# Gate and up products of three feed-forward parts in pairs of PSUM banks, a bank's neighbour handed out next, one modulation eviction a step earlier

**Profiler page.** The page is one execution under the profiler, slowest core; times in us unless marked ns, Lnnn a source line. Parts: engine busy times, 40 slices in busy tenths (PEclk is TensorE's granted clock), DMA queues, the critical chain, the costliest instruction groups (busy, mean ns, idle before and its releaser), DMA issues.

```text
span 1641.1 us, 25527 instructions
## 1 busy us (share of the span) xinstructions
PE 1610.2 (98%) x10737; PEld 1438.7 (88%) x10737; DVE 985.5 (60%) x1664; ACT 827.2 (50%) x1191; POOL 149.2 (9%) x141
## 2 busy tenths in 40 slices
PE   7999999999999999999999999999999999989997
PEld 6888899987889989998899999889888888789986
DVE  5686744445645575446665666567747876654554
ACT  4565543443569854444454464444545546354442
POOL 1220010100002200111001100001000000001100
PEclk9999999999999999999999999999999999999999
DMA  9756866777663355556555576598572564575552
GB/s 322 248 193 231 269 215 225 245 247 245 223 207 105 127 188 185 180 190 219 182 180 177 183 151 185 178 193 167 137 153 70 130 173 164 180 251 169 185 195 77
DMA packets 224417, 309.46 MB, mean 189 GB/s; under 512 B 5004, under 2 KB 146720, under 8 KB 224304
## 3 DMA queue, kind: packets, MB, share of 16 engines
q1 hardware_dynamic: 222208, 301.55, 60.3%
q0 software_dynamic: 1664, 5.84, 1.1%
q10 hardware_dynamic: 432, 0.45, 0.1%
HBM read 306.77 MB, written 1.05 MB: 188 GB/s over the span
## 4 chain that ended last, share of the span: by engine, by line
PE 89%; DVE 6%; ACT 3%; issue 1%; DMA 0%; ACTq 0%; DVEq 0%
PE ps L144 86%; PE ps L147 2%; DVE wl L157 2%; DVE SM L167 1%; DVE MT L167 1%; ACT L153 1%; ACT wh L153 1%; ACT SA L153 1%; DVE X L167 0%; ACT FT L153 0%; DVE MT L164 0%; DMA X<-in_x_dram 0%; DVE SM L163 0%; DVE SA L167 0%; ACT YF L153 0%
## 5 line engine op out<-in xcount | busy, mean ns | idle before, releaser
L157 DVE TENSOR_TENSOR wl<-raw,wh 128x1024 fp32r<-128x1024 f32 x498 | 607.8, 1260 | 406.8 <-ACT wh L153 406.1
L153 ACT ACTIVATE wh<-raw 128x1024 fp32r<-128x1024 f32 x498 | 501.9, 1053 | 232.1 <-PE ps L144 117.7
L144 PE MATMUL ps<-XTH,wh 128*128 128x256 f32 x1792 | 510.8, 285 | 2.7 <-issue 1.9
L144 PE MATMUL ps<-XTH,wl 128*128 128x256 f32 x1792 | 502.8, 281 | 0.6 <-DVE wl L157 0.6
L144 PE MATMUL ps<-XTL,wh 128*128 128x256 f32 x1792 | 502.7, 281 | 0.0
L144 PEld LDWEIGHTS ps<-XTH,wh 128*128 128x128 f32 x1792 | 338.2, 189 | 15.5 <-issue 7.9
L144 PEld LDWEIGHTS ps<-XTL,wh 128*128 128x128 f32 x1792 | 338.2, 189 | 2.8 <-issue 2.4
L144 PEld LDWEIGHTS ps<-XTH,wl 128*128 128x128 f32 x1792 | 338.1, 189 | 0.8 <-DVE wl L157 0.8
L144 PE MATMUL ps<-wh,XTH 128*128 128x512 f32 x352 | 143.0, 406 | 0.0
L144 PE MATMUL ps<-wl,XTH 128*128 128x512 f32 x352 | 139.0, 395 | 0.0
L144 PE MATMUL ps<-wh,XTL 128*128 128x512 f32 x352 | 138.9, 395 | 0.0
(11 more groups left out here) (295 smaller groups left out, 1976.7 us busy)
## 6 DMA issues: line engine op xcount, KB each, us to landing
raw<-in_w_ffn_in_dram SPq DMA_DIRECT2D x66, 1024.0 KB, 5.1
raw<-in_ffn_w_gate_up_dram SPq DMA_DIRECT2D x44, 1024.0 KB, 5.1
raw<-in_w_in_dram SPq DMA_DIRECT2D x40, 1024.0 KB, 8.5
raw<-in_w_ada_dram SPq DMA_DIRECT2D x36, 1024.0 KB, 5.9
raw<-in_w_ffn_out_dram SPq DMA_DIRECT2D x30, 1024.0 KB, 5.1
raw<-in_ffn_w_down_dram SPq DMA_DIRECT2D x20, 1024.0 KB, 5.1
raw<-in_a_w_qkv_dram SPq DMA_DIRECT2D x12, 1024.0 KB, 7.2
raw<-in_kv_w_dram SPq DMA_DIRECT2D x8, 1024.0 KB, 6.1
```

The costliest lines, as they stand in the source:

```text
L144: return NOTHING if self.e is None else self.e.matmul(o, l, r, start=start, stop=stop, skip_group_check=skip)
L153: return self.e.activation(o, i, fn, bias=bias, scale=scale)
L157: return NOTHING if self.e is None else self.e.tensor_tensor(o, a, b, f)
```

**Old kernel.**

| | before |
|---|---|
| median of 3 runs | 1644.69 us (1641.92 to 1645.13) |
| profiled execution | 1642.95 us |
| its span | 1641.1 us |
| TensorE matmul busy | 1610.2 us (98%), 10737 matmuls |
| TensorE weight load busy | 1438.7 us (88%) |
| VectorE busy | 985.5 us (60%) |
| ScalarE busy | 827.2 us (50%) |
| GpSimd busy | 149.2 us (9%) |
| DMA | 309.46 MB, mean 189 GB/s |

**Task.**

```python
D_MODEL, SEQ, D_FF = 1024, 256, 2816

def swiglu(h, w_gate_up, w_down):                       # parts f0 and f1
    gate, up = jnp.split(h @ w_gate_up, 2, axis=-1)
    return (jax.nn.silu(gate) * up) @ w_down

def ffn_sublayer(h, shift, scale, gate, g, w_in, w_out):  # parts e, context and l
    hn = modulate(rmsnorm(h, g), shift, scale)
    a, b = jnp.split(hn @ w_in, 2, axis=-1)
    y = (jax.nn.silu(a) * b) @ w_out
    return h + 0.5 * gate[:, None, :] * y

mods = jnp.split(jax.nn.silu(c) @ w_ada + b_ada, 9, axis=-1)   # the modulation
```

**Change tried.**

`XTH` and `XTL` become the two planes of one tensor `XT`, and the PSUM banks become four pairs of neighbours. In parts f0, f1 and l a product takes a pair: its first 128 features go to one bank and its last 128 to the other, where one matmul of 512 columns streams `XTH` and `XTL` past one load of `wh`, into the two halves of the bank; `wl` with `XTH` is added to the first half as before. VectorE adds the two halves of each bank with a reduction (`pair_sums`, 1024 sums' inputs to 512 outputs for each partition) for the gate and again for the up product; silu now works in place on `SG`, and the multiplication takes both operands from SBUF. `take` prefers the neighbour of the bank handed out last when it is among the first three of the free list, in all stages. The last modulation eviction (`evict(17)` on ScalarE) moves to the step before.

```diff
--- before.py
+++ after.py
@@ -235,8 +235,8 @@
         AB = fixed("AB", [P, 40])
         fixed.o += 32
         xt0 = fixed.o
-        XTH = fixed("XTH", [P, 8, T], F32R)
-        XTL = fixed("XTL", [P, 8, T], F32R)
+        XT = fixed("XT", [P, 2, 8, T], F32R)
+        XTH, XTL = XT[:, 0, :, :], XT[:, 1, :, :]
         C = fixed("C", [P, CK])
         SM = fixed("SM", [P, 248])
         MT = [fixed(f"MT{i}", [P, 512]) for i in range(2)]
@@ -314,7 +314,8 @@
         WST = g_("WST", [P, 4, P])
         WS = g_("WS", [P, 4, P])
 
-        PS = [ctx.enter_context(nc.psum_tensor(f"ps{i}", [P, 512], F32)) for i in range(8)]
+        PP = [ctx.enter_context(nc.psum_tensor(f"ps{i}", [P, 2, 512], F32)) for i in range(4)]
+        PS = [PP[i // 2][:, i % 2, :] for i in range(8)]
 
         every = []
 
@@ -361,6 +362,9 @@
 
         def ps(*key):
             return PS[BANK.get(key, 0)]
+
+        def pair_sums(*key):
+            return PP[BANK.get(key, 0) // 2][:, :, :].rearrange("p f (z t) -> p f t z", z=2)
 
         def done(*key):
             return consumed.at(GROUP.get(key, 0))
@@ -404,6 +408,7 @@
         B_STEPS = (0, "t", 1, "t", "t", 2, "t", "t", 3, "t", "t", "t", "t", "t")
         ctx_groups = ((0, 8), (8, 16), (16, 22))
         wqkv, win = I["a_w_qkv"][0], I["w_in_2"][0]
+        PAIRED = ("f0", "f1", "l")
         GATE_DVE, GATE_PE = (4, 10), (8, 14)
         SIDE = [0, 1, 0, 0, 0, 0, 0, 1, 1, 0, 0, 0, 0, 0]
         I32 = mybir.dt.int32
@@ -416,16 +421,31 @@
 
         def tensor_program(pe):
             free = [(i, ()) for i in range(8)]
-            pieces, subs, ready_pieces, ready_subs = [0], [0], [0], [0]
+            pieces, subs, ready_pieces, ready_subs, latest = [0], [0], [0], [0], [0]
             used, booked = set(), {}
             steps = []
 
             def take(*key):
-                b, frees = free.pop(0)
+                near = [i for i, (b, _) in enumerate(free[:3]) if b == latest[0] ^ 1]
+                b, frees = free.pop(near[0] if near else 0)
+                latest[0] = b
                 for sig, what in frees:
                     pe.wait_ge(*sig.at(*what))
                 BANK[key] = b
                 return PS[b]
+
+            def take_pair(*key):
+                order = {b: i + 8 * any(sig is a_small for sig, _ in frees) for i, (b, frees) in enumerate(free)}
+                _, b = min((max(order[b], order[b + 1]), b) for b in (0, 2, 4, 6) if b in order and b + 1 in order)
+                for z, frees in free:
+                    for sig, what in frees if z // 2 == b // 2 else ():
+                        pe.wait_ge(*sig.at(*what))
+                free[:] = [f for f in free if f[0] // 2 != b // 2]
+                BANK[key] = b
+                return PP[b // 2]
+
+            def give_pair(key, sig, *what):
+                free.extend((BANK[key] + z, ((sig, what),)) for z in range(2))
 
             def give(key, sig, *what):
                 free.append((BANK[key], ((sig, what),)))
@@ -505,6 +525,28 @@
                 GROUP[key] = gs[-1]
                 look_ahead()
 
+            def paired(key, wt, n0, XX, ready):
+                o = take_pair(*key)
+                _, gs = booked.pop(key, None) or piece(wsrc(wt, 0, 8, n0, 256), 8, 256)
+                for f in range(2):
+                    both = o[:, f, :].rearrange("p (z t) -> p z t", z=2)
+                    for i, g in enumerate(gs):
+                        hh = WH[g % NHL][:, :].rearrange("p (k n) -> p k n", k=4)
+                        ll = rest_half(g).rearrange("p (k n) -> p k n", k=4)
+                        for kk in range(4):
+                            k = 4 * i + kk
+                            a, b = hh[:, kk, f * P:f * P + P], ll[:, kk, f * P:f * P + P]
+                            pe.wait_ge(*ready(k))
+                            pe.wait_ge(*cast.at(g))
+                            pe.mm(both, a, XX[:, :, k, :], k == 0, k == 7, True)
+                            pe.wait_ge(*rest.at(g))
+                            m = pe.mm(o[:, f, 0:T], b, XX[:, 0, k, :], False, k == 7, True)
+                        if f == 1:
+                            m.then_inc(*consumed.up(g))
+                            used.add(g)
+                GROUP[key] = gs[-1]
+                look_ahead()
+
             def moving(key, wt, row, n, kts, o, XH, XL, nk, ready):
                 _, gs = piece(wsrc(wt, row + kts[0], len(kts), n, 512), len(kts), 512)
                 last = kts[-1] == nk - 1
@@ -570,6 +612,15 @@
                     yield 0
                     stationary((name, "u", c), w_in, DFF + 256 * c, XH, XL, ready)
                     give((name, "u", c), v_out, name, c)
+                    yield 0
+
+            def hidden_paired(name, w_in, XX, ready):
+                for c in range(11):
+                    paired((name, "g", c), w_in, 256 * c, XX, ready)
+                    give_pair((name, "g", c), v_out, name, "gs", c)
+                    yield 0
+                    paired((name, "u", c), w_in, DFF + 256 * c, XX, ready)
+                    give_pair((name, "u", c), v_out, name, "us", c)
                     yield 0
 
             def gate_row(name, half):
@@ -733,7 +784,7 @@
                 n = f"f{layer}"
                 to_halves(n, blocks_of(YF), normed_ready("n" + n))
                 yield "gap", 1
-                for _ in hidden(n, I["ffn_w_gate_up"][layer], XTH, XTL, half_ready(n), range(11)):
+                for _ in hidden_paired(n, I["ffn_w_gate_up"][layer], XT, half_ready(n)):
                     yield 0 if layer else ("side", "gates")
                 for q, _ in enumerate(rows(n + "d", I["ffn_w_down"][layer], 0, HTH, HTL, NF, hidden_ready(n))):
                     yield "ctx" if layer and q == 3 else 0
@@ -753,7 +804,9 @@
                 held[0] = False
                 yield ("gap", 1) if first else None
                 own_first[0] = False
-                for q, _ in enumerate(hidden(n, w_in, XTH, XTL, half_ready(n), range(11))):
+                steps_of = hidden(n, w_in, XTH, XTL, half_ready(n), range(11)) if first else hidden_paired(
+                    n, w_in, XT, half_ready(n))
+                for q, _ in enumerate(steps_of):
                     if q in GATE_PE:
                         gate_row("g" + n, GATE_PE.index(q))
                     yield ("side", "conv") if first else ("last", 1) if q in (2, 4) else 0
@@ -1237,10 +1290,14 @@
 
             def hidden(name, SGt, temps, H, pairs, h0):
                 for c in pairs:
-                    act.wait_ge(*done(name, "g", c))
+                    if name in PAIRED:
+                        act.wait_ge(*v_out.at(name, "gs", c))
+                    else:
+                        act.wait_ge(*done(name, "g", c))
                     if c > pairs[0]:
                         act.wait_ge(*v_out.at(name, c - 1))
-                    act.act(SGt[:, :], ps(name, "g", c)[:, :], ACT.Silu).then_inc(*a_out.up(name, "sg", c))
+                    gate = SGt if name in PAIRED else ps(name, "g", c)
+                    act.act(SGt[:, :], gate[:, :], ACT.Silu).then_inc(*a_out.up(name, "sg", c))
                     yield
                     act.wait_ge(*v_out.at(name, c))
                     act.act(H[:, 2 * c - h0:2 * c - h0 + 2, :], two(temps[c % 2][:, :]), ACT.Copy).then_inc(
@@ -1622,8 +1679,8 @@
                     yield
                     yield
                 yield
-                yield
                 evict(17)
+                yield
                 yield
 
             def context():
@@ -1757,6 +1814,21 @@
                     if c >= pairs[0] + 2:
                         dve.wait_ge(*g_out.at(name, "hl", c - 2))
                     dve.tt(temps[c % 2][:, :], ps(name, "u", c)[:, :], SGt[:, :], ALU.mult).then_inc(*v_out.up(name, c))
+                    yield
+
+            def hidden_paired(name, SGt, temps):
+                for c in range(11):
+                    tm = temps[c % 2][:, :]
+                    dve.wait_ge(*done(name, "g", c))
+                    dve.red(two(SGt[:, :]), pair_sums(name, "g", c), ALU.add).then_inc(*v_out.up(name, "gs", c))
+                    yield
+                    dve.wait_ge(*done(name, "u", c))
+                    if c >= 2:
+                        dve.wait_ge(*g_out.at(name, "hl", c - 2))
+                    dve.red(two(tm), pair_sums(name, "u", c), ALU.add).then_inc(*v_out.up(name, "us", c))
+                    dve.wait_ge(*v_out.at(name, "us", c))
+                    dve.wait_ge(*a_out.at(name, "sg", c))
+                    dve.tt(tm, tm, SGt[:, :], ALU.mult).then_inc(*v_out.up(name, c))
                     yield
 
             def gated(name, G, gname, x, temps):
@@ -2084,7 +2156,7 @@
                 yield
                 to_halves(n, XTH, XTL, gain("ffn_pre_g", 8 * layer))
                 yield
-                yield from hidden(n, SG[0], MT, range(11))
+                yield from hidden_paired(n, SG[0], MT)
```

(5 more changed lines are left out.)

**Estimate beforehand.** The prediction took TensorE to be bound by the rate at which matmuls start, with no gap between them. Its sum was 1644.7 - 8.8 - 1.3 + 1.5 = 1636.1 us, range 1631 to 1641.

**Effect.** Run time stayed within half a per cent, down by 0.23%.

| | before | after |
|---|---|---|
| median | 1643.91 us (11 runs) | 1640.72 us (1637.16 to 1641.93, 11 runs) |
| ratio, with its 95% interval | 1 | 0.9977 (0.9968 to 0.9986) |
| span of the profiled execution | 1641.1 us | 1638.9 us |

The kernel is 3.2 us faster by the medians, and 3.8 us (2.3 to 5.3) by the ratio. The forecast took 8.6 us off a median of 1644.7 us, which rested on 3 runs; against the 1643.9 us of 11 runs its 1636.1 us are 7.8 us less. 1640.7 us lies inside the stated range, at its upper edge. The executions of one kernel differ with the clock that they were granted: of the eleven of the changed kernel the fastest took 1637.2 us at a mean granted clock of 0.999, the slowest two 1641.8 and 1641.9 us at 0.994 and 0.996.

The account below looks back on a forecast made before the run.

Parts of the forecast that it names:

- A 1.5 us allowance for waits on banks: All stages: a pair needs two free neighbours and the order of banks changes, so 1.5 us was added for waits.
- The saving of a group of matmuls: Gate and up products: a group falls to 0.3442 us, saving 8.3 ns, over 1056 groups 8.8 us.
- One wait on AT less: Last modulation eviction: moving it earlier should remove one wait of TensorE on AT, up to 1.3 us.
- VectorE keeps up with the added reductions: Two products: VectorE needs 7.8 us, with reductions at 1.2 us each, against about 11.0 us for TensorE.
- The strongest way to the other side: Part f0: pairs run short, TensorE waits for a reduction at 22 products, 26 us, ending about 1661; slower overall 0.05.

**Why the prediction was right in its direction and wrong in its size.**

The forecast was 1636.1 us, from a sum that took 8.6 us off the kernel before: 8.8 us saved by pairs, 1.3 us by the eviction, 1.5 us lost to waits on banks. Measured were 1640.7 us against 1643.9, 3.2 us less. Two terms of the sum failed, and both to the same side.

**The main cause of the measured outcome** is that pairs save 5.3 ns in each of 1056 groups of matmuls, 5.6 us in all, and that the new order of banks takes about as much back in the second attention, 5.1 us by the traces. With the preference for the neighbour taken from the attention's score banks alone, the kernel took 1636.1 us, 4.6 us less than with the whole change (3.9 us by the ratios to the kernel before, 0.9953 and 0.9977). With the wait of 1.3 us on AT that is gone the terms come to 5.6 + 1.3 - 5.1 = 1.8 us. The profiled spans are 2.2 us apart (1641.1 and 1638.9) and the medians 3.2; what makes the rest isn't shown. One candidate is part f1 without pairs, which took 124.01 us in the trace of the kernel before, from which the 5.6 us are worked out, and 126.77 us in two others. The rest is less than the spread of one kernel: 11 executions each lie between 1641.9 and 1646.6 us before and between 1637.2 and 1641.9 us after.

**A 1.5 us allowance for waits on banks: the first step that failed.** The forecast knew that the order of banks changes in every stage, and allowed an even trickle. What came was one wait in the second attention: VectorE reads the transposed modulation only behind its other work, and the list in its old order had kept that bank back until it was read. The preference puts a bank ahead of older ones, without a look at whether its reader is through. The wait took 2.6 us, and the granted clock fell from 1.00 to 0.68 in the 4 us from 488 us on, where matmuls start at a lower rate. All together cost 5.1 us by the traces: 3.5 us with the wait and what lies around it, 1.6 us behind it at the lower clock. With the preference alone, put into the kernel before, the time went up to 1651.2 us (ratio 1.0040), so neither pairs nor reductions are needed for the loss; and with pairs but no preference at all the wait was gone. The preference isn't all loss: without it two waits of 2.8 and 2.4 us appear at the head of part l, the kernel took 1641.8 us, and by the traces it is worth about 5 us there. The Trainium skill, page "TensorE: Matmul & The Clock Gate", section "What's actually happening", says that the array's clock is gated down by default and that activity releases it. These traces agree: 1.00 before the wait, 0.68 behind it, 1.00 again in the next window of 4 us.

**The saving of a group of matmuls, put at 8.3 ns and 8.8 us in all: the second step that failed. It is 5.3 ns, 5.6 us.** The forecast added the pitch of a wide matmul of the down stage (0.2267 us) to that of a narrow one (0.1175 us). In the new products the two together take 0.3467 to 0.3470 us, and in part f1 all 352 groups 122.15 instead of 124.01 us. A pitch read in one stage was carried over to another in which weights are held and activations move. That it doesn't carry over shows with four wide matmuls in a row and then four narrow ones: 0.234 us for a wide one, 0.3525 for a group, 1647.2 us for the kernel. With the two planes of activations laid side by side a group still took 0.3467 us, and the kernel 1635.9 us against 1636.1 without that change, so the gap between the planes isn't the reason. Why a pitch is what it is stays open. So does how firm the 5.3 ns are: they rest on the one trace of the kernel before. With only the eviction moved, part f1 took 126.77 us at 0.1200 us a matmul instead of 124.01, the same matmuls in the same banks, while four traces of kernels with pairs show 122.15 to 122.17 us. Against that trace pairs would save 4.6 us in f1 alone, and not 1.9. The Trainium skill, page "TensorE: Matmul & The Clock Gate", section "Wait — 56ns, not 53.3ns?", gives columns / 2.4 GHz and about 2.5 ns as the distance of matmuls at the full clock. By it, as an estimate, a wide one takes 215.8 and a narrow one 109.2 ns, a group would save only the 2.5 ns of one start, and 1056 groups 2.6 us. The traces differ from it: these matmuls, whose operands have the type fp32r, measure 226.7 and 117.4 ns before the change, so the page's fixed cost is too small for them, and the saving of 5.3 ns lies between that estimate and the forecast.

**One wait on AT less, up to 1.3 us: right as to the wait, its worth isn't shown.** The wait at 1475 us is gone. Put alone into the kernel before, the earlier eviction took it away too and gave a ratio of 0.9996 (0.9987 to 1.0005): at most about 2 us, and no gain that could be told from none.

**That 1636.1 us came out with the preference taken from the scores is luck.** That kernel saves 5.6 us by pairs and 1.3 us by the wait on AT, 6.9 us. The forecast had 8.8, 1.3 and -1.5 us and started 0.8 us higher: its too large saving, its allowance and its starting point nearly make up for each other. The profiled spans are 6.8 us apart (1641.1 and 1634.3), which agrees with 6.9 no better than to some 1.7 us: between 1228 and 1236 us, in a stage without pairs, the granted clock is 0.83 and 0.75 in the one trace and 1.00 in the other, (0.17 + 0.25) x 4 = 1.7 us of clock.

**VectorE keeps up with the added reductions: right for the time, too easy in its reason.** A reduction takes 1.21 to 1.22 us, as estimated, and TensorE has no wait of its own for one in the changed kernel. But the forecast compared busy time with the time that TensorE needs. In fact VectorE now has no idle time ahead of a reduction, and it idles 1.65 us ahead of each pair of subtractions, until ScalarE has cast the weights: the two engines wait for each other in turn. In part f1 reductions into MT start 11.26 us apart (649.01 and 660.27 us), while TensorE makes two products in 122.15 / 11 = 11.10 us. So they fall behind by 0.16 us in each pair of products, 1.6 us by the end of the part: TensorE's next product has run for 0.4 us when the first up product's reduction starts, and TensorE's next work for 2.1 us at the last one. TensorE doesn't wait for it here. Whether it would with a further gain of its own wasn't measured.

**The strongest way to the other side** was that in part f0 pairs run short and TensorE waits for a reduction at each product, to end at 1661 us. It didn't happen: TensorE is busy in all of 195 to 333 us, before and after. Its mechanism does appear, at the head of part l, when the preference is taken out everywhere: one wait of 2.4 us for a reduction, beside one of 2.8 us for a bank of transposed activations, and 1641.8 us.

**What to carry to other kernels.**

A rule by which buffers are handed out works on every stage that shares them, and must know when a buffer's last reader is done, not only which buffer it is: compare the new order with the old one for every buffer that is read late. One wait of 2.6 us in TensorE's stream cost 5.1 us here, with the clock that fell behind it, so it paid for a saving of 5.3 ns in each of a thousand groups of matmuls. And a pitch is a number of its own stage: take it where the same operand is held and the same one moves.

**What the runs showed of the hardware that was not expected.**

- Two matmuls of 512 and 256 columns in turn start every 0.3467 us together; four of each kind in turn, with the same sums, take 0.3525 us a pair. The order alone made 6.5 us in the kernel's time.
- The same stream of 1056 matmuls of 256 columns in part f1 ran at 0.1174 us each in one trace and at 0.1200 us in two others, at a granted clock of 1.00 in all, and in one of the two the matmuls went to the same PSUM banks. A single trace is no measure of 2.8 us.
- Whether the 512 columns are one run or two runs of 256 that lie 8 KB apart makes no difference: 0.3467 us in both.
